# Five orders of instructions changed in a two-block transformer kernel: opening, layer 0's gate, layer 1's centring, the seventh square, a fourth output tile

### What is the reference?

```python
# first block: modulation and the filters of the long convolution
sh1, sc1, gt1, ... = split((silu(c) @ ada_w + ada_b), 6)
h = modulate(rms_norm(x, norm1_g), sh1, sc1)
hid = sin(freq * (feats @ w1 + b1)); hid = sin(freq * (hid @ w2 + b2))
filt = (hid @ w3) * exp(-t * deltas)
filt = filt / sum(abs(filt), axis=0)
# second block, for each of two layers (256 tokens, width 1024, all float32)
p = modulate_2(rms_norm_2(x, norm1_g[l]), sh1, sc1) @ w_in[l]
y_a = fourier_mix(p_a)                                # token and channel transforms
y_b = neighbourhood_attention(p_b, ...)
u, v = split(gelu(p_c)); y_c = u * (w_s @ layer_norm(v) + b_s)      # the gate
y_d = rms_norm_2(diff_latent(p_d, ...), g) * (1 - lam_init)
y = concatenate([y_a, y_b, y_c, y_d]) @ w_out[l]
x = x + g1 * y
x = x + g2 * square(relu(modulate_2(rms_norm_2(x, norm2_g[l]), sh2, sc2) @ w_ff1)) @ w_ff2
```

### Which lines change?

Five orders are changed; the products, sums and functions stay the same but for one extra Exp of a single column, whose result nobody reads.

1. Opening: TensorE takes the modulation's second product ahead of the sum of x's squares and the third ahead of the filter's last product; the turns of the last two chunks are placed by hand. ScalarE copies the second sum before the logarithm and the third before the absolute values; VectorE takes two pairs of columns before the reciprocal.
2. Layer 0's gate: the root of the variance and the normalisation come right behind the input tiles instead of after the twelfth attention unit, and an Exp of one column follows the root; the second half of the spectrum is copied one attention step later.
3. Layer 1's centring comes one tile later.
4. The seventh square is added ahead of the eighth tile's residual instead of behind it, in all four norms.
5. The fourth output tile has bank 3 of its own, and its first six products run ahead of the modulation's chunk.

```diff
--- before.py
+++ after.py
@@ -595,10 +595,11 @@
                             pe.wait_ge(S("hy_sin"), 1)
                             pe.matmul(bank[1][0:HY_FFN, 0:T], hy_w2, hid[0:HY_FFN, :], start=True, stop=True)\
                                 .then_inc(S("hy_mm"), 1)
+                            pe.wait_ge(S("base_loaded"), 16)
+                            ada.pe(pe, 1)
                             pe.wait_ge(S("x_sq_added"), 3)
                             pe.matmul(bank[6][:, 0:T], ones[:, :], hT[:, 0, xs], start=True, stop=True).then_inc(S("x_sum"), 1)
-                            pe.wait_ge(S("base_loaded"), 16)
-                            ada.pe(pe, 1)
+                            ada.pe(pe, 2)
 
                             pe.wait_ge(S("hy_sin"), 2)
                             pe.wait_ge(S("hy_w3_loaded"), 16)
@@ -608,8 +609,9 @@
                                     pe.matmul(bank[2 * t + h][:, :], hid[:, t * P:(t + 1) * P],
                                               hy_w3[:, h * HY:(h + 1) * HY], start=True, stop=True)\
                                         .then_inc(S("hy_mm"), 1)
-                            ada.pe(pe, 2)
-                            ada.pe(pe, 3)
+                            ada.turn(pe, 2)
+                            ada.pe(pe, 3, turns=False)
+                            ada.turn(pe, 3)
 
                             pe.wait_ge(S("hy_mag"), 4)
                             pe.wait_ge(S("x_root"), 1)
@@ -754,19 +756,19 @@
                             dve.wait_ge(S("lg_exp"), 1)
                             do(nc.vector.tensor_scalar(la, la, 1.0, None, ALU.add), "lg_one")
                             do(nc.vector.tensor_scalar(log_g[:, :], x, 0.0, None, ALU.min))
+                            dve.wait_ge(S("cols_loaded"), 16)
+                            ada.dve(dve, 1)
+                            ada.dve(dve, 2)
                             dve.wait_ge(S("x_root"), 1)
                             do(nc.vector.reciprocal(rstd[:, xs], rstd[:, xs]))
                             dve.wait_ge(S("lg_ln"), 1)
                             do(nc.vector.tensor_tensor(log_g[:, :], log_g[:, :], lb, ALU.subtract))
-                            dve.wait_ge(S("cols_loaded"), 16)
-                            ada.dve(dve, 1)
                             dve.wait_ge(S("hy_decay_loaded"), 16)
                             for t in range(TT):
                                 for h in range(2):
                                     dve.wait_ge(S("hy_mm"), 3 + 2 * t + h)
                                     do(nc.vector.tensor_tensor(filt[:, 2 * t + h, :], bank[2 * t + h][:, :],
                                                                E1("hy_decay", t * HY, HY), ALU.mult), "hy_filt")
-                            ada.dve(dve, 2)
                             ada.dve(dve, 3)
                             dve.wait_ge(S("first_added"), ADA0)
                             do(add_ada_bias(mod, 0, 4 * ADA0, col("ada_b", 0, 4 * ADA0)), "first_mod")
@@ -845,14 +847,14 @@
                             squares(xT, xs, "x_loaded", "x_sq")
                             act.wait_ge(S("hy_arg"), 2)
                             do(nc.scalar.activation(hid[0:HY_FFN, :], arg, ACT.Sin), "hy_sin")
+                            ada.act(act, 1)
                             act.wait_ge(S("lg_one"), 1)
                             do(nc.scalar.activation(lb, la, ACT.Ln), "lg_ln")
                             root(bank[6], xs, "x_sum", "x_root")
-                            ada.act(act, 1)
+                            ada.act(act, 2)
                             for n in range(4):
                                 act.wait_ge(S("hy_filt"), n + 1)
                                 do(nc.scalar.activation(mag[:, n, :], filt[:, n, :], ACT.Abs), "hy_mag")
-                            ada.act(act, 2)
                             ada.act(act, 3)
                             act.wait_ge(S("first_mod"), 1)
                             shift(xs, 0, "x_unit", "h")
@@ -2283,6 +2285,9 @@
             def ff_bank(m):
                 return bank[m % 3][:, 0:T]
 
+            def out_bank(n):
+                return bank[3][:, 0:T] if n == 3 else ff_bank(n)
+
             def ada_after(l, n):
 
                 m = n - 5
@@ -2430,7 +2435,7 @@
                         def some(n, ks):
                             w = chunk_tile(f[n // 2], GW)
                             for k in ks:
-                                mm = pe.matmul(ff_bank(n), w[:, k, (n % 2) * P:(n % 2 + 1) * P], yT[:, k, :],
+                                mm = pe.matmul(out_bank(n), w[:, k, (n % 2) * P:(n % 2 + 1) * P], yT[:, k, :],
                                                start=k == 0, stop=k == DT - 1)
                             return mm
 
@@ -2450,9 +2455,10 @@
                         pe.wait_ge(S("gated"), 2 * (l + 1))
                         for n in range(3):
                             some(n, (4, 5))
+                        some(3, range(6))
                         (gating, gating_last)[l].pe(pe, 1 - l)
                         for n in range(DT):
-                            if n >= 3:
+                            if n >= 4:
                                 if n % 2 == 0:
                                     wait_chunk(pe, f[n // 2])
                                 pe.wait_ge(S("out_out"), DT * l + n - 2)
@@ -2621,8 +2627,9 @@
                                 act.wait_ge(S("in_out"), IN_BEFORE[l] + n + 1)
                                 for x in (sv, su):
                                     nc.scalar.activation(x, x, ACT.Gelu_apprx_tanh).then_inc(S("gelu"), 1)
-                        if len(TILES[l]) - ATTEND_AT[l] > UNITS:
-                            deviation(l)
+                        deviation(l)
+                        if l == 0:
+                            nc.scalar.activation(lnst[:, 0, 0:1], eps[:, 0:1], ACT.Exp)
                         for s in range(len(TILES[l]) - ATTEND_AT[l], STEPS_X):
                             if s == STEPS_X - 1:
                                 for j in range(2):
@@ -2631,8 +2638,6 @@
                             if l == 0 and s == UNITS:
                                 gating.act(act, 0)
                             attend(l, s)
-                            if s == UNITS:
-                                deviation(l)
                         act.wait_ge(S("y"), 4 * (l + 1))
                         nc.scalar.activation(dsq, yT[:, 6:8, :], ACT.Square).then_inc(S("dsq"), 1)
                         act.wait_ge(S("dsum"), l + 1)
@@ -2750,6 +2755,11 @@
                         all_of(dve, tt(sv, sv, over_rows("ln_g"), ALU.mult))
                         tt(sv, sv, over_rows("ln_b"), ALU.add).then_inc(S("ln"), 1)
 
+                    def spectrum(l, j):
+
+                        dve.wait_ge(S("tdft"), 2 * l + j + 1)
+                        nc.vector.tensor_copy(spec[:, j, :], bank[j][:, :]).then_inc(S("spec"), 1)
+
                     def gated(l):
 
                         dve.wait_ge(S("gelu"), 2 * l + 2)
@@ -2795,16 +2805,18 @@
                                 rope(l)
                             if n >= ATTEND_AT[l]:
                                 attend(l, n - ATTEND_AT[l])
-                            if n == GELU_AT[l]:
+                            if n == GELU_AT[l] + l:
                                 centred(l)
-                        for j in range(2):
-                            dve.wait_ge(S("tdft"), 2 * l + j + 1)
-                            nc.vector.tensor_copy(spec[:, j, :], bank[j][:, :]).then_inc(S("spec"), 1)
+                        spectrum(l, 0)
+                        if l == 0:
+                            normed(l)
+                        else:
+                            spectrum(l, 1)
                         for s in range(len(TILES[l]) - ATTEND_AT[l], STEPS_X):
                             attend(l, s)
-                            if s == UNITS:
-                                normed(l)
-                        if len(TILES[l]) - ATTEND_AT[l] > UNITS:
+                            if l == 0 and s == len(TILES[l]) - ATTEND_AT[l]:
+                                spectrum(l, 1)
+                        if l == 1:
                             normed(l)
                         gated(l)
                         dve.wait_ge(S("droot"), l + 1)
@@ -2817,8 +2829,11 @@
 
                         for n in range(DT):
                             dve.wait_ge(S("out_tile"), DT * l + n + 1)
-                            residual(l, ff_bank(n), 2, n).then_inc(S("out_out"), 1)
-                            add_square(2 * l, n - 1)
+                            residual(l, out_bank(n), 2, n).then_inc(S("out_out"), 1)
+                            if n < DT - 1:
+                                add_square(2 * l, n - 1)
+                            if n == DT - 2:
+                                add_square(2 * l, n)
                         gain_of(mods[1 + l], 32, col("norm2_g_2", 8 * l, 8))
```

(5 more changed lines are left out.)

### Where does the old version spend its time?

The page is one execution under the profiler, slowest core; times in us unless marked ns, Lnnn a source line. Parts: engine busy times, 40 slices in busy tenths (PEclk is TensorE's granted clock), DMA queues, the critical chain, the costliest instruction groups (busy, mean ns, idle before and its releaser), DMA issues. The chain is left out here.

```text
span 1841.4 us, 24571 instructions
## 1 busy us (share of the span) xinstructions
PE 1766.7 (96%) x10852; PEld 1340.5 (73%) x10852; DVE 465.1 (25%) x1012; ACT 319.0 (17%) x722; POOL 0.2 (0%) x4
## 2 busy tenths in 40 slices
PE   5999999999999899999999999999999999999997
PEld 3674887887663566666656686688888876788886
DVE  4310124535024221110101345422100144411001
ACT  4110013104115011000000125221100134211000
POOL 0000000000000000000000000000000000000000
PEclk9999999999999999999999999999999999999999
DMA  9452666568999999999999952386444221454430
GB/s 379 169 228 109 232 231 238 190 248 322 375 370 422 421 419 417 421 421 421 421 421 421 389 206 99 122 323 260 157 158 142 89 107 65 172 205 159 141 112 23
DMA packets 61523, 470.84 MB, mean 256 GB/s; under 512 B 7688, under 2 KB 11177, under 8 KB 12009
## 3 DMA queue, kind: packets, MB, share of 16 engines
q1 hardware_dynamic: 60184, 467.98, 65.0%
q10 hardware_dynamic: 1232, 1.28, 0.2%
HBM read 468.19 MB, written 1.05 MB: 255 GB/s over the span
## 5 line engine op out<-in xcount | busy, mean ns | idle before, releaser
L2479 PE MATMUL bank<-hT,ring 128*128 128x256 f32 x1024 | 222.2, 379 | 0.0
L2502 PE MATMUL bank<-second_work,ring 128*128 128x256 f32 x1024 | 221.3, 379 | 0.0
L2502 PEld LDWEIGHTS bank<-second_work,ring 128*128 128x128 f32 x1024 | 194.6, 190 | 26.5
L2479 PEld LDWEIGHTS bank<-hT,ring 128*128 128x128 f32 x1024 | 194.3, 190 | 26.2
L1327 PE MATMUL bank<-hT,ring 128*128 128x256 f32 x672 | 153.2, 385 | 7.3 <-DMA ring<-in_w_ff 4.4
L1327 PEld LDWEIGHTS bank<-hT,ring 128*128 128x128 f32 x672 | 126.7, 192 | 41.0 <-issue 12.8
L637 PE MATMUL bank<-hT,ring 128*128 128x256 f32 x704 | 153.5, 379 | 0.0
L637 PEld LDWEIGHTS bank<-hT,ring 128*128 128x128 f32 x704 | 133.5, 190 | 18.9 <-issue 1.2
L1769 PE MATMUL bank<-ring,rowsT 128*32 128x512 f32 x1008 | 118.5, 597 | 1.1 <-DMA ring<-in_expert_w 0.8
L1327 PE MATMUL bank<-tmp,ring 128*128 128x256 f32 x384 | 87.2, 382 | 11.2 <-DMA ring<-in_w_ff 5.9
L1327 PEld LDWEIGHTS bank<-tmp,ring 128*128 128x128 f32 x384 | 71.7, 190 | 31.1 <-DMA ring<-in_w_ff 13.0
(11 more groups left out here) (467 smaller groups left out, 1688.3 us busy)
## 6 DMA issues: line engine op xcount, KB each, us to landing
ring<-in_expert_w SPq DMA_DIRECT2D x190, 1024.0 KB, 13.3
ring<-in_w_ff SPq DMA_DIRECT2D x96, 1024.0 KB, 7.0
ring<-in_ada_w SPq DMA_DIRECT2D x36, 2048.0 KB, 8.3
ring<-in_w_in SPq DMA_DIRECT2D x27, 1024.0 KB, 7.3
ring<-in_w_in SPq DMA_DIRECT2D x13, 2048.0 KB, 10.8
ring<-in_w_out SPq DMA_DIRECT2D x12, 1024.0 KB, 6.2
ring<-in_ret_w_o SPq DMA_DIRECT2D x2, 2048.0 KB, 8.3
ring<-in_w_out SPq DMA_DIRECT2D x2, 2048.0 KB, 12.8
```

The source lines that it names most:

```text
L2479: mm = pe.matmul(ff_bank(n), w[:, k, (n % 2) * P:(n % 2 + 1) * P], hT[:, k, xs], start=k == 0, stop=k == DT - 1)
L2502: mm = pe.matmul(ff_bank(FT + i), w[:, f, :], W[:, 16 * h + f, :], start=h == f == 0, stop=h == 1 and f == FT // 2 - 1)
```

### How fast was the old version?

| | |
|---|---|
| time, median of 3 runs | 1842.38 us (1841.78 to 1845.4) |
| the profiled execution | 1843.16 us, span 1841.4 us |
| granted TensorE clock, mean | 0.995 |
| TensorE busy | 1766.7 us, 96% of the span |
| VectorE, ScalarE busy | 465.1 us (25%), 319.0 us (17%) |
| moved by DMA | 470.84 MB, mean 256 GB/s; 379 GB/s in the first 46 us, 421 GB/s from 740 to 1010 us |
| three chunks of the opening's modulation weights | issued between 3.93 and 5.53 us |
| first tile of the first block begins | 41.96 us |

### Faster or slower?

The edit hardly moved the run time (-0.41%).

The changed kernel takes 1836.02 us (median of 20 runs, 1833.89 to 1843.2) and the kernel before 1843.66 us (20 runs, 1841.6 to 1847.38). The ratio is 0.9959, with a 95% interval of 0.9952 to 0.9966: 7.6 us, or 0.41%, faster (6.3 to 8.9 us by the interval).

What follows compares the result with a forecast made beforehand. TensorE was taken as the bound, with only its waits to win: 3.0 + 1.5 + 1.3 + 0.5 + 0.4 = 6.7 us, slightly discounted, giving 1836.0 us, range 1833.0 to 1839.5.

Steps and rivals of the forecast that it cites:

- Opening: Start of the kernel: second projection fills the 3.8 us wait, copies go ahead of absolute values; 3.0 of 6.4 us won.
- Layer 0's gate: Earlier root and normalisation remove about half of 2.7 us in two waits, at two more table loads; 0.5 us won.
- Layer 1's centring: Layer 1's centring, placed later: 0.4 us won.
- The seventh square: Sum of squares: four waits of 3.7 us for the seventh addition shrink to an estimated 0.4 us each; 1.5 us won.
- slightly discounted: Cut on the 6.7 us sum: the expert stretch, with 14.3 us of waits for weights, might not pass on everything.
- the landing of the third chunk of weights alone: Opening: 2 MB chunks land a median 22.4 us after issue, so the third can't start much before 26 us.
- the fourth tile: Fourth output tile: it covers both waits for the normalised attention; 1.3 us won.
- the charge for the other load: Layer 0's gate: one of two extra table loads, 1.28 us each, falls among attention steps and counts as a cost.

### Why was the prediction right in its total and wrong in three of its parts?

**The main cause.** The kernel became 7.6 us faster (6.3 to 8.9) mainly because TensorE, its bound, lost waits on ScalarE and VectorE in the second block. Read where they stood, these gains add up to 5.7 us: gate 1.4, centring 1.3, fourth tiles 1.6, norms 1.3. With the second block's changes alone the kernel was 4.8 us faster (2.8 to 6.8), and in another comparison 5.9 us (ratio 0.9968, 0.9955 to 0.998). The four parts were not run one by one; each is read in the traces at the place of its wait. The opening won 1.9 us in its own place, and how much of that reaches the end is open (below).

That the forecast of 1836.0 us met the measured 1836.02 us is luck. It took 6.4 us (its sum of 6.7, slightly discounted) off 1842.38 us, the median of three runs; the kernel gained 7.6 us on a median of 1843.66 us in twenty. Inside the sum the opening was counted 1.1 us too high, gate and centring together 1.8 us too low.

**The opening: forecast 3.0 us, 1.9 us in its place.** The forecast filled a 3.8 us wait for the squares with the second projection and let the third start not much before 26 us. The step that failed is what it took as the next limit, the landing of the third chunk of weights alone. The second projection's weights ended its wait only at 21.94 us, after VectorE had added the squares (21.49 us), so the wait that was to be filled only changed its name; and the third began at 27.69 us, after 1.43 us for its own weights. The timeline after:

```profile
21.94 3.62 PE L376 MATMUL bank<-ring,cond_pair 128*32 128x128 f32 x64 [4.19 <-DMA ring<-in_ada_w]
...
27.69 1.95 PE L376 MATMUL bank<-ring,cond_pair 128*32 128x128 f32 x64 [1.43 <-DMA ring<-in_ada_w]
```

Nor was the third projection the last limit. In two other executions with the new opening it began 0.6 us earlier, at 27.08 and 27.10 us, and the first tile no sooner (39.58 and 39.50 us against 39.55 us): the last turn waited 1.25 and 1.15 us for ScalarE's copy instead of 0.61 us. The chain to that copy runs through ScalarE's two table loads and root, VectorE's reciprocal and four filter products, and the absolute values.

With the new opening, but the sum of squares put back ahead of the second projection, the first tile came 0.7 us later (40.25 against 39.55 us, one execution). The rest of the 1.9 us goes with the later orders and with the clock. In the old opening TensorE stood 1.6 to 2.6 us for a copy behind the absolute values; in two of five executions the granted clock fell soon after that wait (0.89 on average from 34 to 50 us), and the first tile came 1.3 us later than in the other three, counted from the added squares (20.28 against 18.94 to 18.95 us). In the four executions with the new opening this wait ahead of the fourth projection is gone, and so is the fall: the clock was 1.00 from 34 to 50 us in all of them. The forecast started from one of the two slowed executions.

**Whether the opening's gain reaches the end.** The forecast discounted it, as the experts' stretch waits 14.3 us for weights. A delay of 12.7 us put in at 105 us was still whole behind that stretch (14.5 us, with up to 1.8 us of differences between executions) and cost a ratio of 1.007 (1.0056 to 1.0083), as one put in behind it did (1.0079, 1.0064 to 1.0094). So a delay is passed on; that a gain is, was not shown by it. The whole change beat the same kernel with the old opening by 2.2 us in the medians. Against this stands the new opening alone, with a ratio of 1.0003 (0.9993 to 1.0013), which allows at most 1.3 us. The traces show little of the gain behind the stretch: the same copy there came at 1075.7 us on average in the four executions with the new opening and at 1076.2 us in the four with the old one and no delay ahead of it. The executions differ by up to 4.6 us at that place (1074.40 to 1078.99 us), more than the effect; how much of the 1.9 us arrives on average stays open. If the second block's 5.7 us hold, the whole gain of at least 6.3 us leaves the opening 0.6 us or more; that is an estimate from runs on different chips.

**Layer 0's gate: forecast 0.5 us, 1.4 us measured.** The forecast took half of two waits of 2.7 us in total, put one of two extra table loads under the fourth tile and charged the other to the attention steps. The wait it meant is gone (1.54 us with the old gate), and the first load costs nothing, as the forecast had it: it runs from 1172.68 us, beside the output tiles, and ScalarE then still waits 3.89 us for TensorE. The step that failed is the charge for the other load. The Exp of one column makes it run right behind the root, before the attention steps that are left, while ScalarE has nothing else to do. In an execution with the token transform at full clock, the root's load falls under the transform (L2399) and the extra one under the scores (L2352) behind it, and ScalarE then waits 1.33 us for TensorE:

```profile
1147.33 3.60 PE L2399 MATMUL bank<-c,second_work 128*128 128x512 f32 x8
...
1149.47 1.28 ACT L2603 ACT_TABLE_LOAD   x1
...
1150.86 1.13 PE L2352 MATMUL bank<-dfk,second_work 32*128 32x512 f32 x4
...
1151.08 1.28 ACT L2632 ACT_TABLE_LOAD   x1
...
1153.91 0.37 ACT L2583 COPY tmp<-bank 128x256 f32<-128x256 f32 x1 [1.33 <-PE bank L2371]
```

Without the one-column Exp the load stood ahead of an exponential that TensorE's next turn hangs on; that wait grew from 1.05 to 2.15 us and 0.95 us of the gain was lost, leaving the 0.5 us of the forecast (one execution). The Trainium skill, page "ScalarE: Activation LUTs", section "What ACT_TABLE_LOAD costs", gives about 1283 ns for the load and about 2.66 us for a switch with the drain behind it. The trace agrees with the 1.28 us of the load. It does not show the drain's 1.38 us here: the function began 1.29 us after its load did (1154.86 after 1153.57 us), and a load on the path made the wait 1.1 us longer, so the measured 1.28 us is what counts in this kernel.

**Layer 1's centring: forecast 0.4 us, 1.3 us measured.** The forecast gave no row for its 0.4 us. The step that failed is this size: the waits of the kernel before hold one of 1.3 us for the last attention unit's weights, which the forecast passed over. VectorE had begun the five instructions of the centring and came to that unit behind them. The kernel before and after, the multiplication and the turn that waits for it:

```profile
1560.14 0.75 DVE L2730 SCALAR_TENSOR_TENSOR second_work<-second_work,stat_x 128x512 f32<-128x512 f32 x1
...
1560.95 0.42 PEld L2378 LDWEIGHTS bank<-base,second_work 128*128 128x128 f32 x4 [1.74 <-DVE second_work L2730]
1560.95 0.66 PE L2378 MATMUL bank<-base,second_work 128*128 128x128 f32 x4 [1.34 <-DVE second_work L2730]
```
```profile
1554.57 0.75 DVE L2735 SCALAR_TENSOR_TENSOR second_work<-second_work,stat_x 128x512 f32<-128x512 f32 x1
...
1558.89 0.60 PE L2383 MATMUL bank<-base,second_work 128*128 128x128 f32 x4
```

One tile later, the centring stands behind that unit on VectorE, and the multiplication is done 3.6 us before the turn.

**The seventh square (forecast 1.5, measured 1.3) and the fourth tile (forecast 1.3, measured 1.6)** were read rightly. The product that sums the first seven squares over the partitions runs during the last residual, so that only the last square is waited for, 0.59 us instead of 0.91 us, and the first of the two products is out of the chain (before, the second began 0.53 us behind it, at 1203.72 after 1203.19 us). The two waits of 0.54 and 0.79 us for the normalised attention lie under six products of the fourth tile; the lead grew by 0.79 and 0.86 us there, 0.3 us more in all than the two waits.

### What carries over to other kernels?

Read each wait where it stands and ask what the engine that ended it did just before: an order that costs nothing, one tile later or one table load earlier, was worth the whole wait here, where that engine was idle nearby (1.3 of 1.34 us at layer 1's centring). Work pulled forward into a wait wins only down to the next limit, so look up first when its inputs land, and which chain ends last behind it. And when five small changes are summed, check the parts in the trace; a total that comes out right does not say that its parts were.

### What did the runs show of the hardware that was not expected?

The clock after a wait differs between executions of the same instructions. The token transform of layer 0 comes behind a wait of 1.6 us; it took 3.60 us in six of ten executions, at a granted clock of 1.00, but 4.76 us in the trace before, where the clock was 0.50 (1.2 GHz of 2.4) from 1149 to 1151 us, 4.75 and 4.82 us in the two delayed kernels, and 5.29 us in the trace after, with 0.72 on average from 1151 to 1157 us. One of the six is the changed kernel itself, run again. In the old opening the fourth projection, behind a wait of 2.55 us, took 2.57 us with a granted clock of 0.89 from 34 to 50 us; in another execution, behind 2.03 us, it took 1.96 us with the clock at 1.00, and the first tile came 1.3 us sooner. In the experts' stretch 0.97 instead of 0.99 went with a loss of 3.7 and 4.4 us in two executions. Differences of a few us between two traces are therefore first compared with the clock of the same windows.
